# Transfers at the border to the down product, the output product's side work and the scan outputs, in another order

### Which function is being tuned?

```python
xn = rms_norm(x, norm_mix)
h, gate_b_in, gate_c_in, u, gate_a, gate_s = split(xn @ w_in)
z_a = (gate_b_in * causal_dwconv(gate_c_in * h)) @ w_out_a
ssm_y = gelu(s5_mimo(u, ...))                 # diagonal complex scan, 32 groups, 64 states each
z_b = (ssm_y @ w_glu_a) * sigmoid(ssm_y @ w_glu_b)
x = x + (sigmoid(gate_a) * z_a + sigmoid(gate_s) * z_b) @ w_o
up_a, up_b = split(rms_norm(x, norm_ffn) @ w_up)
x = x + (gelu(causal_dwconv(up_a)) * up_b) @ w_down
x = x + sigmoid(rms_norm(x, norm_ple) @ w_ple_gate) * (p @ w_ple)
y = rms_norm(x, norm_final)
```

### What does the change do?

It touches four places. (1) Scan: the scan's outputs are computed and evicted in two groups of eight, alternating between the parts q = 0 and 1 first; gate and output weights are asked for ahead of the states' transfers; ScalarE copies the next hi half before it evicts the scan's outputs, and VectorE takes the samples' step of the scan after a convolution. (2) Output product: the hi half of a weight tile is made one step earlier in the order of ScalarE, and the lo half ahead of the sum of squares on GpSimd; the turns of p come with products 2, 4 and 6 instead of 2, 3 and 4; the low half of `w_ple` is made in two pieces; the roots come one step earlier. (3) Up loop: transformed weights (`tscr`) are stored one loop turn earlier, the weights' subtractions of the first two tiles stand later, and some evictions change places. (4) Border: the first loads of down weights and of gated rows stand ahead of the store of the last gated tile but one, and the buffers of the first down weights are the other half of `RW` in the semaphores' count.

```diff
+YO = ((0, 0), (0, 1), (1, 0), (1, 1), (0, 2), (0, 3), (1, 2), (1, 3), *((q, s) for q in (2, 3) for s in range(4)))
...
-            return (32 * (FT // 2) if q % 4 < 2 else 0) + 32 * (q // 4) + (16 if s == ND - 1 else 32)
+            return (32 * (FT // 2) if q % 4 >= 2 else 0) + 32 * (q // 4) + (16 if s == ND - 1 else 32)
...
+            gate_load(0, 0, 0)
+            out_load(0, 0, 0)
             states_turn(0)
-            gate_load(0, 0, 0)
+            gate_load(1, 0, 1)
             states_turn(1)
-            out_load(0, 0, 0)
             states_turn(2)
-            gate_load(1, 0, 1)
+            out_load(1, 0, 1)
             states_turn(3)
-            out_load(1, 0, 1)
...
-            for f in range(FT):
+            for f in range(FT - 1):
                 if f:
                     g_store(f - 1)
                 if f + 2 < FT:
                     up_load(f + 2)
-                if f >= 3 and f % 2:
-                    t_store((f - 3) // 2)
-                if f % 2 == 0:
+                if f % 2:
+                    t_store(f // 2)
+                else:
                     t_load(f // 2)
...
             t_store(KD - 1)
+            sp.wait_ge(s_gs, 16 * (FT - 5))
+            sp.wait_ge(s_up, 7 * (FT - 1) + 1)
+            g_load(GA16[:, 0:12:2, :], KD, 6, 0, s_ga[0])
             w_load(2)
             w_load(3)
-            sp.wait_ge(s_gs, 16 * (FT - 1))
-            sp.wait_ge(s_up, 7 * (FT - 1) + 1)
-            g_load(GA16[:, 0:12:2, :], KD, 6, 0, s_ga[0])
+            g_store(FT - 2)
             sp.wait_ge(s_up, 7 * (FT - 1) + 2)
-            g_load(GA16[:, 1:9:2, :], KD + 6, 4, 0, s_ga[0])
             g_load(GA16[:, 11:16:2, :], 0, 3, 0, s_gb)
             g_load(GA16[:, 12:15:2, :], 3, 2, 0, s_gb)
+            sp.wait_ge(s_gs, 16 * (FT - 1))
+            g_load(GA16[:, 1:9:2, :], KD + 6, 4, 0, s_ga[0])
...
+            lo(G_P5 + 1, 1)
             for n in range(NO):
-                if n + 1 < NO:
-                    lo(G_P5 + n + 1, (n + 1) % 2)
+                if n + 2 < NO:
+                    lo(G_P5 + n + 2, n % 2)
                 if n % DT < DT - 1:
                     add_squares(n)
...
+                    hi(g + 2, 0, i * 4 + (n + 1), DT, i, 4)
                     if first:
                         evict_y(0)
-                    hi(g + 2, 0, i * 4 + (n + 1), DT, i, 4)
-                    if first:
                         evict_y(1)
...
+            hi(G_P5 + 1, 1, N_P5)
             for n in range(NO):
                 h, m = divmod(n, DT)
-                if n + 1 < NO:
-                    hi(G_P5 + n + 1, (n + 1) % 2, N_P5 + n)
+                if n + 2 < NO:
+                    hi(G_P5 + n + 2, n % 2, N_P5 + n + 1)
...
-                for k in {3: (0, 1), 4: (2, 3), 5: (4,)}.get(n, ()):
+                for k in {3: (0, 1), 5: (2, 3), 7: (4,)}.get(n, ()):
                     p_hi(k)
...
-            for k in {2: (0, 1), 3: (2, 3), 4: (4,)}.get(n, ()):
+            for k in {2: (0, 1), 4: (2, 3), 6: (4,)}.get(n, ()):
                     transpose_p(k)
...
                     for t in range(4):
                         first_sum(t)
+                    roots_half(0)
                 if n == DT + 1:
-                    roots_half(0)
...
-                b_late(f)
+                if f:
+                    b_late(f)
                 nxt(3)
+                a_late(f)
                 if f == FT - 1:
                     dn_alo(0)
-                a_late(f)
-                if f == FT - 1:
                     dn_alo(1)
-                    dn_alo(2)
                 nxt(4)
                 b_early(f)
+                if f == FT - 1:
+                    dn_alo(2)
```

More of the change, by code:

```diff
@@ L678, in out_load @@
                 load(1, tiles_of(woa, m), CT)
+            gate_load(0, 0, 0)
+            out_load(0, 0, 0)
             states_turn(0)
-            gate_load(0, 0, 0)
+            gate_load(1, 0, 1)
             states_turn(1)
-            out_load(0, 0, 0)
             states_turn(2)
-            gate_load(1, 0, 1)
+            out_load(1, 0, 1)
             states_turn(3)
-            out_load(1, 0, 1)
             for q in (2, 3):
-                sp.wait_ge(s_md, M_YO(q - 2) + 4)
+                sp.wait_ge(s_md, M_YO(0) + (6, 8)[q - 2])
                 load_u(q, UU[q - 2])
@@ L806, in w_load @@
                            D_P4: tscr[k, :, T_4, :], D_P5: tscr[k, :, T_1, :], D_P3: wdn[:, k + KD, 512:D]}[i]
-                    sp.dma_start(w_raw(s), src).then_inc(s_wu[q % 4], 16)
+                    sp.dma_start(w_raw(s), src).then_inc(s_wu[(q + 2) % 4], 16)
             def g_load(dst, t0, n, h, landed):
@@ L966, in _ @@
             pool.wait_ge(s_po, N_P5 + NO)
-            pool.wait_ge(s_xcd, 7 * KH)
+            pool.wait_ge(s_up, 7)
             for f in range(1, FT):
@@ L1103, in evict_states, with evict_y @@
                     evict_misc(k, S[:, 4 * q + j, :, NB:SW], bank(k)[:, 0:2 * UC].rearrange("p (c n) -> p c n", n=UC))
-            def evict_y(q):
-                for s in range(4):
-                    k = M_YO(q) + s
+            def evict_y(half):
+                for r in range(4 * half, 4 * half + 4):
+                    q, s = YO[r]
+                    k = M_YO(0) + r
                     if q == 0:
@@ L1213, in up_hi @@
                     act.wait_ge(s_md, M_PT + 5)
-                    act.wait_ge(s_pwl, 1)
+                    act.wait_ge(s_pwl, 2)
                 else:
@@ L1307, in dn_hi @@
                     step_done(act, s - NW)
-                act.wait_ge(s_wu[s // 2 % 4], w_raw_count(s))
+                act.wait_ge(s_wu[(s // 2 + 2) % 4], w_raw_count(s))
                 copy(WR[:, s % NW, 0, :], w_raw(s)).then_inc(s_whu, 1)
@@ L1351, in _ @@
                 x_hi(X_S4, k)
+            first_quarter(0)
             up_hi(1, 1)
-            first_quarter(0)
             up_hi(1, 2)
@@ L1806, in _ @@
             scan_levels(0, 4)
-            scan_samples()
             conv_b(2)
             va_lo(2)
+            scan_samples()
             scan_spread(0)
@@ L1914, in _ @@
                 tt(x_half(XT, m, h), pair(wo_bank(n)), xr(n), ALU.add).then_inc(s_ev, 1)
-                for k in {3: (0, 1), 4: (2, 3), 5: (4,)}.get(n, ()):
+                for k in {3: (0, 1), 5: (2, 3), 7: (4,)}.get(n, ()):
                     p_lo(k)
-                if n == 5:
+                if n in (4, 6):
                     dve.wait_ge(s_pwh, 1)
-                    tt(PLW[:, :], DST[:, :, :].rearrange("p f n -> p (f n)"), PHW[:, :].bitcast(F32), ALU.subtract).then_inc(s_pwl, 1)
+                    f = n // 2 - 2
+                    w = slice(f * D, (f + 1) * D)
+                    tt(PLW[:, w], DST[:, f, :], PHW[:, w].bitcast(F32), ALU.subtract).then_inc(s_pwl, 1)
                 if n == DT - 1:
@@ L2085, in _ @@
                 nxt = (lambda idx: up_lo(f + 1, idx)) if f + 1 < FT else dn_wlo
-                if f + 1 < FT:
+                if 0 < f < FT - 1:
                     for t in range(4):
@@ L2090, in _ @@
                 third(f)
+                if f == 0:
+                    for t in range(4):
+                        w_sum(1, t)
+                    b_late(0)
                 nxt(0)
@@ L2437, in inputs_to_states, with outputs @@
                     last.then_inc(s_md, 1)
-            def outputs(q):
-                if q == 0:
+            def outputs(half):
+                if half == 0:
                     pe.wait_ge(s_to, 32 * CH)
                     pe.wait_ge(s_wc, 64)
[L2445 to L2448, removed]
+                for r in range(4 * half, 4 * half + 4):
+                    q, s = YO[r]
+                    pe.wait_ge(s_ul[q], 160 * (1 + q // 2))
+                    pe.wait_ge(s_sc[q], 64)
+                    b = misc(M_YO(0) + r)
                     for idx in range(2):
@@ L2561, in p_product @@
                     pe.wait_ge(s_ev, N_P5 + NO - 1)
-                    pe.wait_ge(s_pwl, 1)
+                    pe.wait_ge(s_pwl, 2)
                 elif m == 1:
```

### What did one profiled run look like?

How to read it: one execution, slowest core, us unless ns; L and a number is a source line. 1 busy time by engine, 2 the same in 40 slices (tenths; PEclk the granted TensorE clock), 3 DMA queues, 4 the chain that set the end, 5 groups by cost and what they waited for, 6 DMA issues and landing times.

```text
span 1519.3 us, 26659 instructions
## 1 busy us (share of the span) xinstructions
PE 1470.4 (97%) x11022; PEld 1452.6 (96%) x11022; DVE 925.6 (61%) x1263; ACT 562.8 (37%) x816; POOL 263.1 (17%) x149
## 2 busy tenths in 40 slices
PE   7999999999999999899999999999997999999998
PEld 7899999999999999789999999999997999999998
DVE  4997697233322222276877777777774697568355
ACT  6212311333322322253533334333333443336344
POOL 1222221112212213552111111101011000001120
PEclk9999999999999999999999999999999999999999
DMA  6715436522211116444423444444436953322312
GB/s 190 219 53 129 75 68 161 156 72 76 76 40 55 47 37 188 146 139 154 126 90 129 131 139 140 140 139 140 140 112 239 346 182 97 98 77 96 101 39 112
DMA packets 204556, 185.90 MB, mean 122 GB/s; under 512 B 22144, under 2 KB 169260, under 8 KB 202974
## 3 DMA queue, kind: packets, MB, share of 16 engines
q1 hardware_dynamic: 197794, 175.81, 38.4%
q10 hardware_dynamic: 6656, 8.57, 1.6%
HBM read 134.15 MB, written 49.12 MB: 121 GB/s over the span
## 4 chain that ended last, share of the span: by engine, by line
PE 65%; issue 23%; DVE 4%; POOL 4%; ACT 2%; DMA 1%; SPq 0%; POOLq 0%; ACTq 0%; DVEq 0%
PE PS L2614 27%; PE PS L2640 14%; PE PS L2239 6%; PE PS L2543 4%; PE PS L2684 4%; POOL WL L910 3%; PE PS L2325 2%; PE PS L2574 2%; PE PS L2310 1%; PE PS L2666 1%; PE PS L2434 1%; PE PS L2745 1%; PE PS L2298 1%; DMA XN<-in_x_prompt 0%; PE PS L2424 0%
## 5 line engine op out<-in xcount | busy, mean ns | idle before, releaser
L2614 PE MATMUL PS<-XC,WR 128*128 128x256 f32 x3696 | 440.1, 281 | 3.4 <-DVE TC L1988 2.0
L2614 PEld LDWEIGHTS PS<-XC,WR 128*128 128x128 f32 x3696 | 439.4, 188 | 4.1 <-issue 1.8
L910 POOL TENSOR_TENSOR WL<-WST,WH 128x1024 fp32r<-128x1024 f32 x72 | 173.7, 2414 | 758.1 <-ACT WH L981 758.1
L2640 PE MATMUL PS<-AR,WR 128*128 128x256 f32 (+1 forms) x1848 | 221.8, 283 | 8.2 <-issue 8.2
L2640 PEld LDWEIGHTS PS<-AR,WR 128*128 128x128 f32 x1848 | 221.7, 190 | 8.3 <-issue 8.3
L981 ACT ACTIVATE WH<-WST 128x1024 fp32r<-128x1024 f32 x72 | 72.5, 1008 | 258.6 <-PE PS L2239 165.0
L2239 PE MATMUL PS<-XH,WH 128*128 128x344 f32 x672 | 143.9, 322 | 1.9 <-POOL WL L910 1.3
L2239 PE MATMUL PS<-XL,WH 128*128 128x344 f32 x672 | 142.5, 320 | 0.0
L2239 PE MATMUL PS<-XH,WL 128*128 128x344 f32 x672 | 141.9, 319 | 0.0
L964 POOL TENSOR_TENSOR TP<-TP 128x512 f32<-128x512 f32 x44 | 63.1, 1434 | 385.9 <-DMA TP<-in_w_down 381.2
L2239 PEld LDWEIGHTS PS<-XH,WH 128*128 128x128 f32 x672 | 112.3, 188 | 2.8 <-POOL WL L910 1.6
(11 more groups left out here) (360 smaller groups left out, 2371.5 us busy)
## 6 DMA issues: line engine op xcount, KB each, us to landing
WU<-in_w_up SPq DMA_DIRECT2D x44, 512.0 KB, 5.7
WST<-in_w_in SPq DMA_DIRECT2D x32, 512.0 KB, 4.5
gscr<-TC SPq DMA_DIRECT2D x22, 516.0 KB, 3.3
TP<-in_w_down SPq DMA_DIRECT2D x22, 512.0 KB, 6.2
tscr<-TP SPq DMA_DIRECT2D x11, 1024.0 KB, 8.0
RW<-tscr SPq DMA_DIRECT2D x44, 256.0 KB, 3.3
RW<-in_w_down SPq DMA_DIRECT2D x33, 256.0 KB, 5.7
WST<-in_w_o SPq DMA_DIRECT2D x16, 512.0 KB, 3.7
```

The costliest lines, as they stand in the source:

```text
L910: nc.gpsimd.tensor_tensor(WL[:, w], WST[:, slot, 0:tiles * P], WH[:, w].bitcast(F32), ALU.subtract).then_inc(s_wl, 1)
L2614: last = mm(pair_cols(b, c), WR[:, idx, lo, w], xc(idx, xl, k)[:, HCOLS[c]], start=(first and k == 0 and r == 0), stop=(k == KH - 1 and r ...
L2640: last = mm(pair_cols(DN_BANK[p], c), WR[:, s % NW, lo, p * P:(p + 1) * P], AR[s % NA][:, xl, HCOLS[c]], start=(i in DN_FRESH and k == 0 a ...
```

### How long did it take before?

| | |
|---|---|
| median of 3 runs | 1522.26 us (1521.99 to 1522.85) |
| profiled execution, its own time / span | 1521.1 us / 1519.3 us |
| TensorE matmul busy | 1470.4 us, 97% |
| VectorE, ScalarE, GpSimd busy | 61%, 37%, 17% |
| granted TensorE clock, mean | 0.992 |
| DMA, mean over the span | 122 GB/s |

### What was expected?

The prediction took TensorE's matmuls, busy for 97% of the span, as the bound, so only its waits could go: 8 + 9 + 2 = 19 us, less 2 us kept back, 1522.3 - 17 = 1505 us; range 1499 to 1514 us in 8 of 10.

### Did it help?

The edit saved 1.6% of the run time.

The median fell from 1522.55 us (4 runs) to 1497.83 us (4 runs, 1495.41 to 1500.92): 24.7 us, ratio 0.9839 with a 95% interval of 0.982 to 0.9857. The profiled execution of after took 1500.92 us, the slowest of its four; that of before took 1521.1 us, a little under its median. Between these two executions the span falls by 1519.3 - 1499.1 = 20.2 us; the medians are 4.5 us further apart.

What follows compares the result with a forecast made beforehand.

Steps and rivals of the forecast that it cites:

- 19 us of TensorE's waits: Whole kernel: 8 us at the border, 9 in the output product and 2 for scan outputs, gate loads and roots.
- 2 us kept back: Whole kernel: 2 us taken off the 19 us gain for waits that only move to other places.
- the change can gain only where TensorE stands still: Whole kernel: TensorE's weight-times-data products set the time, its matmuls busy for 97% of the span.
- forecast 9 us: Output product: of 11.0 us of waits for lo halves and turns of p, 9 us go.
- 1 us for the roots: Roots: the change there is worth perhaps 1 us.
- forecast 8 of 10.2 us: Border to the down product: of 8.2 us there and 2.0 us before the last up products, 8 us go.
- the 2.2 us that the forecast left: Border: rest of the 10.2 us, as four younger rows must be stored and read back behind several megabytes.
- forecast 1 us: Scan: outputs in alternating groups and earlier gate loads are worth perhaps 1 us.
- The way to the other side: Sync queue: a load ahead blocks it, scan transfers or up-loop stores come late, about 1528 us; slower by over 0.2%: chance 0.04.

Runs made afterwards that it cites:

- the second trace: Trace of the kernel after, run again without edit beside the kernel before: median 1496.73 us; the traced execution took 1500.5 us.

### Why was the prediction too high, and its range too narrow?

The forecast was 1505 us (1499 to 1514), as 19 us of TensorE's waits less 2 us kept back; 1497.83 us came out, and 1496.73 us when the kernel after was run again. The direction was right, and so was the sum of the waits: TensorE's waits, all lines together, were 43.6 us before, 24.2 us in the first trace after and 25.1 us in a second one, so 18.5 to 19.4 us went. (Its whole idle time, span less busy time, fell by 19.6 and 18.6 us.) In part that was luck: single terms missed by up to 1.4 us, and the misses cancel.

Two steps failed. The first is the 2 us kept back for waits that only move: on balance none did. The second is the sentence that the change can gain only where TensorE stands still, which puts the time of the matmuls at a constant: the medians fell by 24.7 and 26.5 us, 5 to 8 us more than the idle time in the traces. The matmuls' time goes with the granted clock, for which the sum had no term; how much of the 5 to 8 us that explains is worked out below.

**Main cause.** TensorE stood still less in two places. In the output product, waits of 5.6 us for lo halves of weights, 2.7 + 2.7 us for the turns of p and 1.0 us for the roots fell to 1.2 us; with this part alone the kernel took 1509.65 us against 1522.82 us. At the border to the down product the gap fell from 8.2 to 3.3 us, and 2.0 us of waits in the up product went; with this part alone, where the gap was 3.0 us and 0.5 of the 2.0 us stayed, it took 1514.88 us. What was left over, the scan and the start of the up loop, made no measurable difference by itself (1523.06 us), at a lower mean clock (0.9886 against 0.9905). As measured these three parts add to 20.9 us, short of the whole. At equal mean clock (1.49 us for each 0.001, see below) they come to 12.7, 5.2 and 2.6 us, 20.5 in all, and the whole to 21.3: an estimate, but it leaves little for the parts helping one another. In the same way the output product's 12.7 come from the hi and lo halves made earlier by themselves (0.5 us as measured, 5.3 at equal clock), the turns of p moved by themselves (5.2 and 6.1) and 1.0 us of waits for the roots.

**The output product (forecast 9 us, and 1 us for the roots).** Measured: 12.0 - 1.2 = 10.8 us of waits. Nothing moved to other places in this stage: a lo half now starts before GpSimd's sum of squares, and a full product passes between pairs of turns. In the trace the stage fell by 13.5 us; with this part alone by 15.1 us. The difference to the waits is clock: the stage's matmuls were busy for 102.75 us before, 98.4 us with this part alone. But they were busy for only 98.7 us, too, in an execution that kept all the old stops of this stage (only the border was changed there). So it isn't shown that taking the stops away gave this clock back.

**The border (forecast 8 of 10.2 us).** Measured: 4.9 us of the gap and 2.0 us in the up product, 6.9 us; in the second trace 5.3 and 1.5 us. That rows would still have to come back from memory was right: four were read back, and the store of the last of them was still to come. The price was higher than the 2.2 us that the forecast left. The store now runs amid the loads: it landed 8.7 us after its issue, where before, with little else in flight, it took 2.7 us, and the queue stood 6.6 us for it. Whether another order would take away the last 3.3 us, no run shows.

**Scan and start of the up loop (forecast 1 us).** In the scan the waits changed places (a lo half's 1.3 us and 0.6 us went, but the wait before the scan's outputs rose from 0.7 to 2.1 us, and one for a transfer came). Two stops in the first up tile, 1.4 us in all, which the forecast left out, went away.

**The 2 us kept back.** There was no ground for them in the rows. Some waits moved, as in the scan, but the sum that went is the sum that was counted. In the up product TensorE waited no more at all in the first trace after, and 0.5 us in the second.

**The clock (not in the sum).** Over 27 executions of the kernel before, a straight line through time and mean granted clock falls by 1.49 us for each 0.001. That is the price of running at the lower level: a stretch at half speed that lowers the mean by 0.001 is 2 x 0.001 x 1522 = 3 us long and loses half of it, 1.5 us. The kernel before spread over 1516.6 to 1530.2 us that way, the whole change over 1495.4 to 1500.9 us. When it was run again, its mean clock was 0.9942 against 0.9907 of before, 5.2 us by that line. But the mean also counts the clock while TensorE stands, and the gap of 8.2 us at 0.69 makes 8.2 x 0.31 / 1519 = 0.0017 of it, some 2.5 us that cost nothing. So of the 26.5 us, some 3 to 5 are clock (an estimate) and 21 to 24 are left, where the traces have 18.6 to 19.6 us of idle time. The 2 to 5 us between them stay open: both traces of after fell on the slowest execution of their group, so no trace shows a faster one. That is also why the stages add to only 20.2 us.

What the clock is worth in one stage was shown by a trace in which the border alone was changed: its output product has the same code and waits as before, took 112.3 instead of 116.3 us, and was granted 1.00 instead of 0.96. The Trainium skill (TensorE: Matmul & The Clock Gate, "HAM oscillation — how this bites in real kernels") has it that idle gaps send TensorE's clock back to half. By that rule the border's gap has to be followed by slow matmuls, and the trace of before agrees (windows: stretch, length, busy us and instructions, granted clock, DMA share, GB/s):

```profile
1168.00:1172.00 4.00, 0.00 (x0) 0.83 1.05 391
1172.00:1176.00 4.00, 0.30 (x1) 0.50 1.05 391
1176.00:1180.00 4.00, 4.00 (x20) 0.50 1.05 388
1180.00:1184.00 4.00, 4.00 (x32) 0.89 1.05 388
1184.00:1188.00 4.00, 4.00 (x36) 1.00 1.05 395
```

20 matmuls in a busy window at 0.50, where a window at 1.00 has 36. The shorter gap of after, 3.3 us, was followed by slow matmuls too, so little clock came back at this place:

```profile
1154.00:1158.00 4.00, 4.00 (x22) 0.59 0.94 334
```

The clock also fell where TensorE had not stood at all. In the first trace after, its 20 products of one column for the sums of squares ran from 639.6 to 641.6 us and again from 686.8 to 688.8 us, without a stop around them. Behind each the clock fell:

```profile
640.00:645.00 5.00, 5.00 (x35) 0.69 0.55 172
...
690.00:695.00 5.00, 5.00 (x25) 0.69 0.39 136
```

The second of these is why the product with `w_ple` took 1.4 us longer. In the second trace after, the same products were followed by 1.00. So the list of waits does not tell where the clock will fall. That fewer stops always raise the mean clock, no run shows: with the hi and lo halves alone made earlier the waits for them fell by 4.4 us and the mean clock too, to 0.9875, and the time stayed at 1522.74 us. Why is open.

**The range.** It ended 1.2 us above the median. Without the 2 us kept back the sum stood at 1503 us, and the range left 4 us below that, where executions of the kernel before alone spread over 13.6 us with the clock.

**The way to the other side** (a load that stands ahead blocks the in-order queue and starves the up loop), which would have given 1528 us, didn't come about: the up product fell from 443.5 to 439.1 us.

### What carries over to other kernels?

Where TensorE is busy nearly all the time, the list of its waits is a good budget for a reordering: here the lines that were counted came to 19 us, and 18.5 to 19.4 us went. A share kept back for "moved" waits needs a row that names the next releaser. Look at the granted clock of each stage beside its waits: it made up to 4 us in one stage with the same code and the same stops, and it differs from execution to execution. So compare kernels at equal clock before a difference of some microseconds is explained: the earlier hi and lo halves by themselves looked worth 0.5 us, and some 5 us at equal mean clock. Remember that the mean also counts the clock while the engine stands. In an in-order queue of transfers, what waits for a late semaphore belongs behind what could already run; the loads that depend on it keep its full latency.

### What did the runs show of the hardware?

- Executions of one program differ by up to 13.6 us of 1522 us, and the time follows the mean granted clock (1.49 us for each 0.001). The Trainium skill (TensorE: Matmul & The Clock Gate, "What's actually happening") puts the ramp penalty, for modelling, under 1% of a typical kernel span. The spread between executions is another quantity, of the same size here (13.6 / 1522 = 0.9%) and over half as much as the whole change brought; no run here takes the ramp by itself.
- The clock fell after stops that were short: around 590 us in the kernel before, TensorE had stood for 1.5 and 1.2 us, and the 5 us from 590 us on were granted 0.54. With the same stops in another execution they were granted 1.00.
- The clock fell without a stop, behind 20 products of one column each (0.69 over 640 to 645 us in the kernel after), and in another execution of the same kernel it did not.
- The last stage, unchanged in every kernel here, took 120.9 us in the trace of before (granted 1.00) and 126.1 us with only the scan and the start of the up loop changed (0.95).
